# A multiplication that walks its operands by tokens instead of by residues, in an eight-core decoder layer

## The chip, the cores and the metric

The program runs on the 8 NeuronCores of one Trainium2 chip. The batch has 16 sequences; each core works on two of them and nothing passes between the cores. The time is the device time of the slowest core, in microseconds (us). A core has a matrix engine (TensorE, PE in the profile), a vector engine (VectorE, DVE), a scalar engine (ScalarE, ACT), GpSimd (POOL) and SyncE (SP), which each work through their own instructions in order and meet at semaphores.

## What is computed

A decoder layer: a half-step SwiGLU feed-forward network, a mixer of two kinds of attention heads side by side, an output projection, a second half-step network, and a last RMSNorm. Model width 1024, sequence 2048, heads of 64. The change touches one step of the dilated heads. In the reference each of three (window, dilation) branches has its own softmax, and the branches are merged by their denominators:

```
DIL_CONFIGS = ((128, 1), (512, 4), (2048, 16))
def dilated_attention(q, k, v):
    for window, dilation in DIL_CONFIGS:
        o, l = dilated_branch(q, k, v, window, dilation)   # l: log of the softmax denominator
        outs.append(o); lses.append(l)
    wts = jax.nn.softmax(jnp.stack(lses, axis=0), axis=0)
    return jnp.sum(wts[..., None] * jnp.stack(outs, axis=0), axis=0)
```

Merged this way, the result is the sum of the three branches' unnormalised outputs divided by the sum of their three denominators.

## The kernel before

A core works through its two sequences one after the other, each in the stages: feed-forward 1, mixer, output projection, feed-forward 2. In the mixer the 16 half-width heads are taken in eight units: four pairs of dilated heads (u = 0 to 3), then four differential heads (u = 4 to 7). The order of everything in the mixer is written out by a planner in Python (`make_slots`): a list of slots, each with one batch of scores (`dve_mask`, exponentials, values two slots later), and beside it one item of the next unit's input projection with its rotary embedding, and the stages that finish a tile of 512 tokens. Each engine walks the same list of slots, so an engine that is late in one slot is late for all that stands behind it.

A dilated pair has four tiles of 512 tokens. The sums of the outputs X and of the denominators Y of a tile come in two parts. The dilation-16 branch is copied from PSUM (the matmul accumulators) to the buffer `acc` (by ScalarE for X, and VectorE's L1308 for Y). The other two branches are added to it by two VectorE instructions at L1321 into `xy`, a float32 buffer of 128 partitions by two halves of 512: X in half 0, Y in half 1. One slot later ScalarE turns Y into 1/Y (L1093 and L1095: logarithm, then exponential of its negative). Another slot later VectorE multiplies the two halves at L1328 (`dve_tile_mul`) and writes bf16 to `mixB`, from which the output projection reads.

In `xy` the tokens of a tile stand by residue: token t = 16 i + r is at place 32 r + i, since the dilated branches are computed so. `mixB` wants them in the order of tokens, at place t. So L1328 also permutes. It runs 4 times for each of 4 pairs in each of 2 sequences, 32 times in all, each with 512 elements in a partition.

Around it on VectorE stand: the mask multiplications (L1304, bf16, most of 1024 elements), for which the value matmuls (L818, L829) wait; the sine products of the rotary embedding (L1283), for which the rotation bank's next user on TensorE (L713, L765) and GpSimd's sum (L537) wait; L1308 and L1321, which free the accumulator banks for the next tile's value matmuls. On TensorE the large pieces of this stage are the input projections (L689, eight matmuls of 512 columns to an item). On GpSimd, L537 adds the two rotary products; for the queries of dilated heads it reads both float32 inputs with a step of 16 elements, for the others in a row (`rope_src`).

The next use of `xy` waits for the multiplication (semaphore `dve_mul`), and so does the first differential tile of a sequence, whose buffer lies over `xy`; the output projection waits for it too, long afterwards.

Of the kernel before, what the change touches and what calls it, by code (L numbers as in the profile page):

```python
# [12 lines left out]
ALU = mybir.AluOpType  # L13
# [222 lines left out]
def build_nc():  # L236
# [76 lines left out]
    mixB = U16[:, 14336:22528].rearrange("p (s t) -> p s t", s=4)  # L313
# [13 lines left out]
    xy = hb32.rearrange("p (h t) -> p h t", h=2)  # L327
# [10 lines left out]
    def sem(name):  # L338
        return es.enter_context(nc.semaphore(name))
# [24 lines left out]
    dve_acc, dve_mul, dve_d, dve_od, dve_ssd = sem("dve_acc"), sem("dve_mul"), sem("dve_d"), sem("dve_od"), sem("dve_ssd")  # L364
# [960 lines left out]

    def dve_tile_mul(e, tile):
        e.wait_ge(act_nr, tile.k + 1)
        e.tensor_tensor(out=mixB[:, tile.u, tile.t * 512:(tile.t + 1) * 512].rearrange("p (i r) -> p r i", r=16),  # L1328
                        in0=xy[:, 0, :].rearrange("p (r i) -> p r i", r=16),
                        in1=xy[:, 1, :].rearrange("p (r i) -> p r i", r=16), op=ALU.mult).then_inc(dve_mul, 1)  # L1330

    def dve_tile_out(e, b):

# [55 lines left out]
    def dve_attention(e, seq):  # L1389
        for s in SLOTS[seq]:  # L1390
            if s.b is not None and s.b.masked:
                dve_mask(e, s.b)
            if s.item is not None and s.item.u == 0 and s.item.r is not None:
                dve_cosine(e, s.item)
            if s.rot is not None:
                dve_sine(e, s.rot)
            if s.dhb is not None:
                dve_tile_scale(e, s.dhb)
            if s.tt is not None:
                dve_tile_mix(e, s.tt)  # L1400
            if s.ev is not None:
                if s.ev.kind == "d16":
                    dve_tile_y(e, s.avs[-1])
                else:
                    dve_tile_add(e, s.avs[-1])
            if s.mul is not None:
                dve_tile_mul(e, s.mul)
            if s.dpart is not None:
                dve_tile_out(e, s.avs[-1])
            if s.dnorm is not None:  # L1410
                dve_tile_norm(e, *s.dnorm)
# [115 lines left out]
```

## Time and profile before

| | |
|---|---|
| Time, median of 3 runs | 3125.27 us (3123.76 to 3127.62) |
| Profiled execution, its own time | 3150.29 us |
| Span of the profiled core (core 7) | 3148.1 us |
| Spans of the 8 cores | 3113.5 to 3148.1 us |
| Mean granted TensorE clock, core 7 / the highest core | 0.965 / 0.978 of full speed |
| TensorE busy | 2891.9 us (92%) |
| VectorE busy | 1487.5 us (47%) |
| ScalarE busy | 1165.7 us (37%) |
| GpSimd busy | 513.5 us (16%) |
| L1328, 32 instructions | 2329 / 2350 / 4004 ns (least, median, most) |

The profile is one execution, read on its slowest core, whose span lies some 25 us above the median of the timed runs; the cores differ by the clock that TensorE was granted. Busy is the time in which an engine has an instruction at work. The dilated part of the mixer runs from about 585 to 810 us in the first sequence and from about 2130 to 2360 us in the second. A line such as L1328 is a line of the kernel.

### The profile page before, as it was taken

The numbers are of one execution on the slowest core, as the hardware profiler recorded it, in microseconds if no ns is written. First come the engines' busy times: TensorE is split into PE (matmuls) and PEld (weight loads), VectorE is DVE, ScalarE is ACT, GpSimd is POOL, SyncE is SP. The second block draws the span as 40 slices with busy tenths as digits, with TensorE's granted clock in tenths as the row PEclk, the third lists the DMA queues.
The fourth block names the chain that finished last, engine by engine and source line by source line (L and its number), as shares of the span: only waits on it lengthen the run. The fifth ranks groups of instructions, "written<-read, shape, count | busy, mean of one in ns | idle before, by whom it ended". The sixth has DMA issues, their size and how long they took to land.

```text
span 3148.1 us, 53729 instructions; the slowest of 8 cores (3113.5 to 3148.1 us)
## 1 busy us (share of the span) xinstructions
PE 2891.9 (92%) x18192; PEld 1410.5 (45%) x18192; DVE 1487.5 (47%) x2225; ACT 1165.7 (37%) x1862; POOL 513.5 (16%) x576
## 2 busy tenths in 40 slices
PE   4899999888888899999999999988887889999999
PEld 2344444444454444444444444444444454444444
DVE  2345225577556632243254543267775556234235
ACT  3201115566666630110173110166675566201114
POOL 0010010445323000100000100014533320000010
PEclk8899999999999988999999999999999989999999
DMA  6232130111003210320448420301010031122132
GB/s 158 41 54 38 17 54 11 18 15 15 15 15 49 33 40 15 61 41 1 61 123 252 67 41 1 54 14 18 15 19 12 11 55 28 27 44 41 17 54 107
DMA packets 62609, 138.02 MB, mean 44 GB/s; under 512 B 7952, under 2 KB 8080, under 8 KB 62352
## 3 DMA queue, kind: packets, MB, share of 16 engines
q0 software_dynamic: 47232, 86.00, 18.1%
q1 hardware_dynamic: 15120, 48.60, 4.7%
q8 instruction: 160, 2.62, 0.3%
q14 instruction: 97, 0.79, 0.1%
HBM read 203.79 MB, written 16.78 MB: 70 GB/s over the span
## 4 chain that ended last, share of the span: by engine, by line
PE 76%; DVE 10%; issue 7%; ACT 5%; DMA 2%; POOL 0%; DVEq 0%; SPq 0%; ACTq 0%; POOLq 0%
PE pall L614 19%; PE pall L620 19%; PE pall L635 18%; PE pall L689 6%; PE pall L852 3%; PE pall L803 3%; ACT U L1066 2%; DVE U L1283 2%; PE pall L731 1%; PE pall L694 1%; DVE U L1304 1%; PE pall L603 1%; PE pall L818 1%; PE pall L746 1%; DVE o_b L1366 1%
## 5 line engine op out<-in xcount | busy, mean ns | idle before, releaser
L1026 ACT ACTIVATE U<-pall 128x512 f32<-128x512 f32 x352 | 209.9, 597 | 1437.1 <-PE pall L614 1432.7
L614 PE MATMUL pall<-hT,U 128*128 128x512 bf16 x2816 | 687.5, 388 | 17.9 <-ACT U L1026 11.9
L1187 DVE TENSOR_TENSOR U<-U,pall 128x512 bf16<-128x512 f32 x352 | 241.8, 688 | 949.3 <-PE pall L620 906.3
L620 PE MATMUL pall<-hT,U 128*128 128x512 bf16 x2816 | 679.1, 385 | 1.7 <-DVE U L1187 1.7
L635 PE MATMUL pall<-U 128*128 128x512 bf16 x2816 | 625.9, 383 | 0.2 <-DVE x_sb L1178 0.2
L1066 ACT ACTIVATE U<-pall 128x1024 bf16<-128x1024 f32 (+1 forms) x472 | 430.3, 935 | 163.4 <-PE pall L731 121.0
L1178 DVE SCALAR_TENSOR_TENSOR x_sb<-pall,x_sb 128x512 f32<-128x512 f32 x512 | 351.6, 691 | 215.7 <-PE pall L635 197.5
L614 PEld LDWEIGHTS pall<-hT,U 128*128 128x128 bf16 x2816 | 280.0, 100 | 364.8 <-issue 65.1
L620 PEld LDWEIGHTS pall<-hT,U 128*128 128x128 bf16 x2816 | 279.0, 99 | 346.2 <-issue 42.4
L635 PEld LDWEIGHTS pall<-U 128*128 128x128 bf16 x2816 | 275.8, 99 | 330.4 <-issue 30.5
L689 PE MATMUL pall<-hT,U 128*128 128x512 bf16 x1280 | 321.5, 394 | 22.0 <-DVE U L1283 14.3
L1304 DVE TENSOR_TENSOR U<-U,maskb 128x1024 bf16<-128x1024 bf16 (+2 forms) x280 | 221.6, 794 | 205.0 <-ACT U L1066 204.5
L537 POOL TENSOR_TENSOR U<-U 128x512 bf16<-128x512 f32 x128 | 197.2, 1541 | 193.3 <-DVE U L1283 191.7
L803 PE MATMUL pall<-U 128*128 128x129 bf16 x2176 | 182.9, 229 | 27.3 <-DVE hb L1350 16.7
L473 POOL DMA_DIRECT2D U<-ffn_down x88 | 48.3, 552 | 977.8 <-PE pall L635 887.2
L689 PEld LDWEIGHTS pall<-hT,U 128*128 128x128 bf16 x1280 | 117.0, 100 | 166.3 <-issue 57.4
L528 POOL TENSOR_TENSOR U<-junk,U 128x512 f32<-128x512 bf16 x112 | 142.3, 1271 | 300.4 <-ACT junk L1049 299.8
L803 PEld LDWEIGHTS pall<-U 128*128 128x128 bf16 x2176 | 137.7, 102 | 81.3 <-issue 70.1
L464 POOL DMA_DIRECT2D U<-ffn_gate x88 | 47.9, 545 | 756.4 <-PE pall L614 716.4
L731 PE MATMUL pall<-U 64*128 64x512 bf16 (+3 forms) x640 | 120.1, 371 | 14.7 <-ACT U L1066 14.6
L1283 DVE TENSOR_TENSOR U<-pall,U 128x512 f32<-128x512 f32 x128 | 87.6, 685 | 70.7 <-PE pall L713 69.1
L603 PE MATMUL pall<-ident,hb 128*128 128x128 bf16 x768 | 65.7, 235 | 59.5 <-DVE hb L1161 59.5
(95 smaller groups left out, 2123.4 us busy)
## 6 DMA issues: line engine op xcount, KB each, us to landing
U<-ffn_gate POOLq DMA_DIRECT2D x88, 256.0 KB, 6.7
U<-ffn_up POOLq DMA_DIRECT2D x88, 256.0 KB, 7.7
U<-ffn_down POOLq DMA_DIRECT2D x88, 256.0 KB, 8.3
x_sb<-x SPq DMA_DIRECT2D x32, 512.0 KB, 14.5
y<-U SPq DMA_DIRECT2D x32, 512.0 KB, 3.5
U<-w_in POOLq DMA_DIRECT2D x48, 256.0 KB, 3.7
U<-x SPq DMA_DIRECT2D x16, 512.0 KB, 3.5
U<-w_out POOLq DMA_DIRECT2D x16, 256.0 KB, 12.3
```

Source lines behind the costliest of these rows:

```text
L537: e.tensor_tensor(out=rope_dst(it), in0=rope_src(t1b[:, k, :], it), in1=rope_src(t2b[:, k, :], it), op=ALU.add).then_inc(pool_add, 1)
L614: ins = e.matmul(pb[k], lhsT=wg_r[:, c % NWG, dc, :], rhs=hT[:, dc, ts], start=dc == 0, stop=dc == 7)
L620: ins = e.matmul(pb[2 + k], lhsT=wu_r[:, c % NWG, dc, :], rhs=hT[:, dc, ts], start=dc == 0, stop=dc == 7)
L635: ins = e.matmul(pb[4 + yi % 4], lhsT=aT[:, cc % 8, b * 128:(b + 1) * 128], rhs=wd_r[:, cc % 6, dh * 512:(dh + 1) * 512], start=cc == grp[ ...
L689: ins = e.matmul(bank, lhsT=w[:, dc, :], rhs=hT[:, dc, tq * 512:(tq + 1) * 512], start=dc == 0, stop=dc == 7)
L731: ins = e.matmul(pb[2 * kp + c][:, 0:w], lhsT=K[ps, b.m * 128:(b.m + 1) * 128], rhs=Q[ps, b.t * 512 + b.c0:(b.t + 1) * 512], start=True, s ...
L803: ins = e.matmul(out, lhsT=P[:, c, j * 128 - b.c0:(j + 1) * 128 - b.c0], rhs=Vd[b.u % 2][:, b.m, 0:129], start=b.m == 0 and (j == 0 or (j ...
L1026: e.activation(out=sg[:, k, :], in_=pb[k], func=AF.Silu).then_inc(act_silu, 1)
L1066: e.activation(out=PT[:, b.n % 4, :, lo:hi], in_=pall[:, 2 * kp:2 * kp + 2, lo:hi], func=AF.Exp, scale=0.125).then_inc(act_e, 1)
L1178: e.scalar_tensor_tensor(out=xs, in0=pb[4 + yi % 4], scalar=0.5, in1=xs, op0=ALU.mult, op1=ALU.add).then_inc(dve_y, 1)
L1187: e.tensor_tensor(out=aT[:, c % 8, tq * 512:(tq + 1) * 512], in0=sg[:, k, :], in1=pb[2 + k], op=ALU.mult).then_inc(dve_aT, 1)
L1304: e.tensor_tensor(out=v, in0=v, in1=m, op=ALU.mult).then_inc(dve_m, 1)
```

## The change

The same 512 products are computed, from the same places in `xy` to the same places in `mixB`. What changes is the order in which the instruction goes through them. Before, the pattern walks residue by residue (`p r i`, i innermost): both inputs are read in a row (float32, step 4 bytes), and the output is written with a step of 16 bf16 elements, 32 bytes. Now it walks token by token (`p i r`, r innermost): the output is written in a row (step 2 bytes), and both inputs are read with a step of 32 float32 elements, 128 bytes.

```diff
--- before.py
+++ after.py
@@ -1325,9 +1325,9 @@
 
     def dve_tile_mul(e, tile):
         e.wait_ge(act_nr, tile.k + 1)
-        e.tensor_tensor(out=mixB[:, tile.u, tile.t * 512:(tile.t + 1) * 512].rearrange("p (i r) -> p r i", r=16),
-                        in0=xy[:, 0, :].rearrange("p (r i) -> p r i", r=16),
-                        in1=xy[:, 1, :].rearrange("p (r i) -> p r i", r=16), op=ALU.mult).then_inc(dve_mul, 1)
+        e.tensor_tensor(out=mixB[:, tile.u, tile.t * 512:(tile.t + 1) * 512].rearrange("p (i r) -> p i r", r=16),
+                        in0=xy[:, 0, :].rearrange("p (r i) -> p i r", r=16),
+                        in1=xy[:, 1, :].rearrange("p (r i) -> p i r", r=16), op=ALU.mult).then_inc(dve_mul, 1)
 
     def dve_tile_out(e, b):
```

No instruction is added, removed or moved on any engine, and no wait changes. On VectorE the 32 instructions of L1328 stand at the same places as before; only their access patterns differ.

## Rows read from the trace of the kernel before

**Rows 1.** The profile's page: TensorE's busy line, and the chain by engine.
```profile
PE 2891.9 (92%) x18192; PEld 1410.5 (45%) x18192; DVE 1487.5 (47%) x2225; ACT 1165.7 (37%) x1862; POOL 513.5 (16%) x576
...
PE 76%; DVE 10%; issue 7%; ACT 5%; DMA 2%; POOL 0%; DVEq 0%; SPq 0%; ACTq 0%; POOLq 0%
```

**Rows 2.** Busy time by stretch: two head pairs of the dilated stage (us, counts; clock).
```profile
604.00:660.00 56.00, 47.82 (x494) 23.94 (x494) 43.18 (x43) 37.86 (x56) 25.89 (x20) 0.97 0.14 20
660.00:715.00 55.00, 46.95 (x489) 23.49 (x486) 42.47 (x43) 37.72 (x56) 25.35 (x20) 0.97 0.10 15
```

**Rows 3.** Groups by line and shape, VectorE (busy us, mean ns, idle before).
```profile
L1328 DVE TENSOR_TENSOR U<-hb 128x512 bf16<-128x512 f32 x32 | 82.0, 2562 | 0.0
...
L1380 DVE TENSOR_TENSOR hbt<-hb,sz 128x512 bf16<-128x512 f32 x16 | 11.0, 690 | 7.1 <-ACT sz L1102 6.9 <-issue 0.2
```

**Rows 4.** Instructions in order, VectorE, 670 to 686 us (start, duration; idle before).
```profile
670.53 2.35 DVE L1328 TENSOR_TENSOR U<-hb 128x512 bf16<-128x512 f32 x1
672.50 1.46 DVE L1304 TENSOR_TENSOR U<-U,maskb 128x1024 bf16<-128x1024 bf16 x1
673.88 0.68 DVE L1283 TENSOR_TENSOR U<-pall,U 128x512 f32<-128x512 f32 x1
...
675.96 1.29 DVE L1321 TENSOR_TENSOR hb<-pall,U 128x512 f32<-128x512 f32 x2
...
680.52 2.36 DVE L1328 TENSOR_TENSOR U<-hb 128x512 bf16<-128x512 f32 x1
682.50 0.89 DVE L1304 TENSOR_TENSOR U<-U,maskb 128x1024 bf16<-128x1024 bf16 x1
685.46 0.69 DVE L1304 TENSOR_TENSOR U<-U,maskb 128x1024 bf16<-128x1024 bf16 x1 [2.07 <-ACT U L1066]
```

**Rows 5.** Instructions in order, TensorE, 671 to 685 us.
```profile
671.90 1.89 PE L689 MATMUL pall<-hT,U 128*128 128x512 bf16 x8
674.71 0.38 PE L713 MATMUL pall<-junk,perm 128*128 128x512 bf16 x1 [0.92 <-DVE U L1283]
...
677.50 0.41 PE L818 MATMUL pall<-U 128*64 128x128 bf16 x8 [0.91 <-DVE hb L1321]
...
684.11 0.41 PE L818 MATMUL pall<-U 128*64 128x128 bf16 x8
```

**Rows 6.** Instructions in order, VectorE, 703 to 709 us.
```profile
703.36 4.00 DVE L1328 TENSOR_TENSOR U<-hb 128x512 bf16<-128x512 f32 x1
707.00 0.88 DVE L1304 TENSOR_TENSOR U<-U,maskb 128x1024 bf16<-128x1024 bf16 x1
707.80 0.68 DVE L1308 COPY U<-pall 128x512 f32<-128x512 f32 x1
```

**Rows 7.** Instructions in order, TensorE, 708 to 714 us.
```profile
708.73 0.41 PE L818 MATMUL pall<-U 128*64 128x128 bf16 x8 [2.08 <-DVE U L1308]
...
710.68 2.96 PE L689 MATMUL pall<-hT,U 128*128 128x512 bf16 x8
```

**Rows 8.** Instructions in order, GpSimd: a step of one, and of sixteen elements.
```profile
612.97 1.27 POOL L537 TENSOR_TENSOR U<-U 128x512 bf16<-128x512 f32 x1
...
703.22 1.95 POOL L537 TENSOR_TENSOR U<-U 128x512 bf16<-128x512 f32 x1
```

**Rows 9.** Instructions in order, VectorE, at the stage's change from dilated to differential.
```profile
808.34 2.33 DVE L1328 TENSOR_TENSOR U<-hb 128x512 bf16<-128x512 f32 x1
810.78 0.20 DVE L1345 RECIPROCAL rr<-pall 128x6 f32<-128x6 f32 x1
```

**Rows 10.** Instructions in order, TensorE, same place.
```profile
812.48 1.07 PE L803 MATMUL pall<-U 128*128 128x129 bf16 x16 [1.46 <-DVE hb L1350]
```

**Rows 11.** Busy time by stretch, with the granted clock: 709 to 711 us.
```profile
709.00:711.00 2.00, 1.63 (x20) 0.78 (x16) 1.50 (x3) 1.55 (x3) 0.90 (x1) 0.62 0.00 0
```

**Rows 12.** The chain of waits in order of time: first slow projection of six.
```profile
654.82 3.56 PE pall L689 x8
```

**Rows 13.** Instructions in order, TensorE: last slow projection of six.
```profile
2314.84 3.02 PE L689 MATMUL pall<-hT,U 128*128 128x512 bf16 x8
```

## The prediction

> **What bounds the kernel now.** I read the page first. TensorE is busy for 92% of the span and has 76% of the chain that ended last; VectorE has 10% of that chain [rows 1]. The whole of the change lies in one VectorE instruction, L1328, so the next view was the groups by line and shape: L1328 ran 32 times, 2562 ns on average, 82.0 us in all, never after an idle stretch [rows 3]. Beside it in the same view stands L1380, which also reads 512 float32 elements from each of two sources in on-chip memory and writes 512 bf16 elements, all in a row: 690 ns. So the permutation is what costs, about 1.7 us of each L1328.
>
> How much of this is on the path is decided where it stands. In the dilated stage TensorE is busy for some 47 to 48 us of each head pair's 55 to 56, VectorE for 42 to 43 [rows 2]: TensorE leads, but about 8 us a pair are its gaps. The instructions in order show which gap belongs to which L1328. The four of a pair stand in three situations:
>
> The first of a pair (at 670.53) lies in a full VectorE queue: mask product, sine product, mask, sine, the two additions follow without a pause [rows 4]. TensorE meanwhile waits 0.92 us for the sine product and then 0.91 us for the additions [rows 5]. This one is on the path in full.
>
> The second and third (at 680.52, and one more alike some 10 us later) do not hold TensorE up. After the second, the mask product ends at 682.50 + 0.89 = 683.39, and VectorE then has nothing until 685.46, when ScalarE's exponentials come [rows 4]; the value matmuls that need that mask begin at 684.11 with no wait marked [rows 5]. What is saved here turns into VectorE idle time.
>
> The fourth stands among the next pair's first instructions. At 703.36 it takes 4.00 us and the mask product and the copy L1308 begin only at 707.00 and 707.80 [rows 6]; TensorE has sat idle for 2.08 us when L1308 lets it go on at 708.73 [rows 7]. The 4.00 us are not the instruction's own: GpSimd's L537 runs from 703.22 for 1.95 us [rows 8], and 4.00 less the overlap of 1.81 is 2.19. VectorE waited for the memory port that both use, then ran. In each sequence the last fourth stands at the change to the differential heads; there the reciprocals wait for its end (808.34, then 810.78) and TensorE waits 1.46 us for the copies behind them [rows 9, 10].
>
> **What the new walk costs.** The write in a row saves; the reads with a step of 128 bytes cost. No VectorE instruction of this trace reads with a step, so I bound it. From below: reads with a step are free, 0.69 us as for L1380 [rows 3]. From above, on the side of no loss: a read with a step costs what the write with a step costs now, 2.35 us [rows 4]; if the two inputs have to pay one after the other, it is 0.69 + 2 x 1.66 = 4.0 us. Between them lies one row of the same kind on another engine: GpSimd's L537 reads two float32 inputs with a step of 16 elements (64 bytes) in 1.95 us, and reads them in a row in 1.27 us [rows 8]. That is 0.68 us for 512 elements of two inputs. I take this surcharge: 0.69 + 0.68 = 1.37 us. It is the nearest row, since both inputs are read with a step there and neither engine's address step is short.
>
> The Trainium skill (GPSIMD Engine Reference, section 7, Performance pitfalls for Q7 kernels) says that GpSimd's reads with an inner step over 8 bytes cost half as much again per element. This trace agrees for GpSimd: 1.95 to 1.27 is 1.54 [rows 8]. Applied as a ratio to VectorE's 0.69 us it would give 1.06 us instead of 1.37, some 5 us less in the sum below.
>
> **The sum.** From the start of L1328 to the end of the mask product behind it there are now 682.50 + 0.89 - 680.52 = 2.87 us [rows 4]. With 1.37 us for the first, 0.69 for the mask product alone, and the overlap of about 0.08 between neighbours, it is 1.98. So 0.89 us are saved at each place that is on the path. The tail of the stepped write, which makes the mask product 0.89 long instead of 0.69, is in this number.
>
> First of a pair: 4 pairs x 2 sequences = 8 places x 0.89 = 7.1 us. TensorE's idle time there is 0.92 + 0.91 [rows 5], enough to take it; before the first of these two gaps TensorE is at L689 until 673.79, so it cannot gain more than 0.92 there, and the second follows from the same queue.
>
> Fourth of a pair: again 8 places x 0.89 = 7.1 us. Where GpSimd holds the port at the start, the 1.81 us remain and only the run behind them shrinks. The two of them at the change of heads save about 0.98 of a gap of 1.46 [rows 10]; I leave them at 0.89.
>
> Second and third: 16 instructions, nothing.
>
> The clock: just behind the fourth one's gap the granted clock falls (0.62 on average from 709 to 711 us, that is, part of it at 1.2 GHz of 2.4 [rows 11]), and the next eight matmuls of L689 take 2.96 us instead of 1.89 [rows 5, 7]. There are six such projections, 3.56 us the first, 3.02 the last [rows 12, 13], together 7.3 us over 6 x 1.89. All follow TensorE's longest gaps. The gap shrinks from 2.1 to some 1.2 us and does not go; I count half of the 7.3, 3.6 us.
>
> GpSimd's products are released earlier at the port; they wait mostly for others, so I count nothing. There is no added wait, instruction or transfer.
>
> Sum: 7.1 + 7.1 + 3.6 = 17.8 us. Against the profiled execution's own 3150.3 us this gives 3132.5. That execution lies 25 us above the median of the timed runs, by its slow core's clock; the places are the same in every execution, so I take the same 17.8 us from 3125.3: 3107.5, rounded to 3107 us, 0.6% less.
>
> **Rivals.**
>
> Reads as dear as the write. If a step of 128 bytes costs VectorE what a step of 32 bytes costs it in the output, L1328 stays near 2.35 us and the time near 3125 us. For it: each element still lies in another place, only on the input side. Against it: the written elements are 2 bytes and the read ones 4, and GpSimd's surcharge is 0.68 us, not 1.66. The same outcome follows if the saving is real but something else takes it at the on-path places, for instance ScalarE's exponentials coming no earlier; the rows at 670 us speak against that, since the queue there has no idle entry.
>
> The two inputs pay one after the other (slower). Then L1328 takes 4.0 us, 1.66 more. The on-path places lose 16 x 1.66 = 26.6 us. The slack behind the second and third is used up: behind the second the mask product would end at 685.05, 0.94 us after TensorE wants it at 684.11, so 16 x 0.94 = 15 us more. Together 42 us: 3167 us. It decides as soon as L1328 exceeds 2.35 us; at 2.7 us the loss would already be 16 x 0.35 = 5.6. For it: two stepped streams now stand where one did. Against it: GpSimd reads two with a small surcharge. The Trainium skill (Advanced Engine Details and Errata, section Memory Cachelines) says that on-chip memory is kept in 16-byte lines and that an access pays when it does not get at least two hits from a line. By that rule the old write pays once and the new walk pays on both inputs, which speaks against this change; no row here tells whether two inputs pay together or in turn.
>
> Free reads. If only the write pays, L1328 takes 0.69 us: 1.58 saved at 16 places is 25 us, and with all of the clock's 7.3 it is 33 us: 3093 us. This is the forecast's own lower end.
>
> **How the numbers follow.** Forecast, with surcharges from nothing to about 1.3 us: 0.70. Reads as dear, or the saving taken by another wait: 0.18. Slower: 0.12. A difference of under 0.2%, 6 us, can't be told from no change. The forecast's own range is 3093 to 3118. The range of 8 in 10 leaves out the slower case and the last bit of the free one: 3095 to 3128. Faster 0.70, same 0.18, slower 0.12.
>
> **What would show it.** In the changed kernel's profile: L1328's usual duration (1.37 us if right; under 0.8 free reads; 2.3 or 4 the rivals); the mask product behind it back at 0.69 us; the 0.92 us gap before L713 gone and L1308's gap down to some 1.2 us; the head pair shorter than 55 us by 2 us or more; the idle entries of L1304 behind the second and third longer by 0.9; fewer or shorter slow projections. The prediction would be wrong if L1328 fell and the pair's length did not, or if the slow projections stayed or grew in number as gaps move.

## The result and the profile after

The changed kernel takes 3093.49 us (median of 4 runs, 3091.48 to 3096.77); the kernel before, with one more run beside it, 3126.44 us. The ratio is 0.990 (95% interval 0.9885 to 0.9915): about 33 us, or 1.0%, faster. In some executions the cores of a die have a lower clock and take some per cent longer; here and below, ratios use only the others. The prediction said 3107 us, 18 less, in a range of 3095 to 3128. The sign was right, the gain was almost twice the forecast, and the median lies 1.5 us under the range.

The page after, the lines that answer to [rows 1]:

```profile
span 3090.6 us, 53729 instructions; the slowest of 8 cores (3082.9 to 3090.6 us)
...
PE 2856.8 (92%) x18192; PEld 1403.1 (45%) x18192; DVE 1440.1 (47%) x2225; ACT 1165.4 (38%) x1862; POOL 504.2 (16%) x576
...
PE 78%; DVE 9%; issue 6%; ACT 4%; DMA 2%; POOL 0%; DVEq 0%; SPq 0%; ACTq 0%; POOLq 0%
```

VectorE is busy for 47 us less. By the groups, L1328 has 38 us less (82.0 us in [rows 3], 43.7 now), and the 1024-wide mask products L1304, which nobody changed, 14 us less (164.7 before, 150.5 now); the two groups come to more than 47, since the records of neighbours overlap. That second number is the key to what the prediction missed.

L1328 itself, the view of one line (duration in ns least/median/most, first and last start), after:

```profile
L1328 DVE TENSOR_TENSOR U<-hb x32: 1115/1150/2770, 615.0 to 2301.1; 128x512 bf16<-128x512 f32 x32
```

1.15 us instead of 2.35. The new walk did what it says.

Where the time went is best seen in the length of the dilated stage from the start of its first L1328 to the start of its last, since little else moves (between 2 and 3 us, told at the end). Two rows of the same view, core 0, first sequence, before and then after:

```profile
L1328 DVE TENSOR_TENSOR U<-hb x16: 2327/2354/3996, 613.7 to 805.8; 128x512 bf16<-128x512 f32 x16
```

```profile
L1328 DVE TENSOR_TENSOR U<-hb x16: 1126/1156/2759, 614.4 to 792.2; 128x512 bf16<-128x512 f32 x16
```

That is 192.1 against 177.8 us; in the second sequence 193.4 against 178.7. Together 29.0 of the 29.8 us by which this core's spans differ (3116.3 and 3086.5). Medians over the eight cores: 192.7 and 193.4 before, 178.1 and 180.3 after, 27.7 us less. Everything below is told in this stage length. From core to core it scatters by some 2 us before and under 2 us after, and in e4 and e6 below by 3 to 6.5 us.

On VectorE, core 7 after, one head pair (answers to [rows 4] and [rows 6]):

```profile
665.74 1.13 DVE L1328 TENSOR_TENSOR U<-hb 128x512 bf16<-128x512 f32 x1
666.78 0.69 DVE L1304 TENSOR_TENSOR U<-U,maskb 128x1024 bf16<-128x1024 bf16 x1
...
674.65 1.17 DVE L1328 TENSOR_TENSOR U<-hb 128x512 bf16<-128x512 f32 x1
676.61 0.69 DVE L1304 TENSOR_TENSOR U<-U,maskb 128x1024 bf16<-128x1024 bf16 x1 [0.79 <-ACT U L1066]
...
685.04 1.15 DVE L1328 TENSOR_TENSOR U<-hb 128x512 bf16<-128x512 f32 x1
...
688.22 0.69 DVE L1304 TENSOR_TENSOR U<-U,maskb 128x1024 bf16<-128x1024 bf16 x1 [1.43 <-ACT U L1066]
...
696.95 2.77 DVE L1328 TENSOR_TENSOR U<-hb 128x512 bf16<-128x512 f32 x1
699.65 0.67 DVE L1304 TENSOR_TENSOR U<-U,maskb 128x1024 bf16<-128x1024 bf16 x1
...
716.91 1.17 DVE L1328 TENSOR_TENSOR U<-hb 128x512 bf16<-128x512 f32 x1
```

The starts give the pair's four intervals. Before, the same pair's third place and the next pair's first are not in the rows above; they are:

```profile
690.91 2.34 DVE L1328 TENSOR_TENSOR U<-hb 128x512 bf16<-128x512 f32 x1
...
694.10 1.23 DVE L1304 TENSOR_TENSOR U<-U,maskb 128x1024 bf16<-128x1024 bf16 x1 [0.33 <-ACT U L1066]
...
725.90 2.36 DVE L1328 TENSOR_TENSOR U<-hb 128x512 bf16<-128x512 f32 x1
```

| interval, core 7 | before | after | difference |
|---|---|---|---|
| first to second | 9.99 | 8.91 | -1.08 |
| second to third | 10.39 | 10.39 | 0 |
| third to fourth | 12.45 | 11.91 | -0.54 |
| fourth to next first | 22.54 | 19.96 | -2.58 |

On TensorE the same pair after (answers to [rows 5] and [rows 7]; the bracket is the idle time before and who ended it):

```profile
668.83 0.38 PE L713 MATMUL pall<-junk,perm 128*128 128x512 bf16 x1
...
671.63 0.41 PE L818 MATMUL pall<-U 128*64 128x128 bf16 x8 [0.91 <-DVE hb L1321]
...
701.17 0.41 PE L818 MATMUL pall<-U 128*64 128x128 bf16 x8 [0.94 <-DVE U L1308]
...
702.24 0.39 PE L765 MATMUL pall<-ident,U 128*128 128x128 bf16 x4
702.77 1.89 PE L689 MATMUL pall<-hT,U 128*128 128x512 bf16 x8
```

The wait before L713 is gone, the one for the additions (L1321) stayed at 0.91, L1308's went from 2.08 to 0.94 us, and the projection behind it takes 1.89 us instead of 2.96. Before, TensorE also waited ahead of L765 there; that wait is gone too:

```profile
710.16 0.59 PE L765 MATMUL pall<-ident,U 128*128 128x128 bf16 x4 [0.37 <-DVE U L1283]
```

### The profile page after: what moved, and what is told of

Same layout as the page of the kernel before. It is cut to its first block, busy times and chain, and to the rows that moved or that the text cites. A ratio compares the mean times of both kernels' runs of the same rounds, so it can differ in the third digit from the quotient of the medians.

```text
span 3090.6 us, 53729 instructions; the slowest of 8 cores (3082.9 to 3090.6 us)
## 1 busy us (share of the span) xinstructions
PE 2856.8 (92%) x18192; PEld 1403.1 (45%) x18192; DVE 1440.1 (47%) x2225; ACT 1165.4 (38%) x1862; POOL 504.2 (16%) x576
## 4 chain that ended last, share of the span: by engine, by line
PE 78%; DVE 9%; issue 6%; ACT 4%; DMA 2%; POOL 0%; DVEq 0%; SPq 0%; ACTq 0%; POOLq 0%
PE pall L614 19%; PE pall L620 19%; PE pall L635 18%; PE pall L689 6%; PE pall L852 3%; PE pall L803 3%; ACT U L1066 2%; PE pall L694 2%; PE pall L731 1%; DVE U L1283 1%; PE pall L818 1%; PE pall L603 1%; PE pall L746 1%; DVE o_b L1366 1%; PE pall L765 1%
## 5 line engine op out<-in xcount | busy, mean ns | idle before, releaser
L614 PE MATMUL pall<-hT,U 128*128 128x512 bf16 x2816 | 677.6, 384 | 17.3 <-ACT U L1026 11.4
L620 PE MATMUL pall<-hT,U 128*128 128x512 bf16 x2816 | 667.6, 380 | 1.2 <-DVE U L1187 1.2
L635 PE MATMUL pall<-U 128*128 128x512 bf16 x2816 | 616.9, 379 | 0.2 <-DVE x_sb L1178 0.2
L1178 DVE SCALAR_TENSOR_TENSOR x_sb<-pall,x_sb 128x512 f32<-128x512 f32 x512 | 351.3, 690 | 207.1 <-PE pall L635 191.7
L689 PE MATMUL pall<-hT,U 128*128 128x512 bf16 x1280 | 316.9, 389 | 20.6 <-DVE U L1283 14.3
L1304 DVE TENSOR_TENSOR U<-U,maskb 128x1024 bf16<-128x1024 bf16 (+2 forms) x280 | 203.6, 730 | 229.5 <-ACT U L1066 229.0
L537 POOL TENSOR_TENSOR U<-U 128x512 bf16<-128x512 f32 x128 | 194.6, 1520 | 173.3 <-DVE U L1283 172.8
L689 PEld LDWEIGHTS pall<-hT,U 128*128 128x128 bf16 x1280 | 115.7, 99 | 161.0 <-issue 49.1
L528 POOL TENSOR_TENSOR U<-junk,U 128x512 f32<-128x512 bf16 x112 | 136.0, 1215 | 299.6 <-ACT junk L1049 299.5
L852 PE MATMUL pall<-U 128*128 128x512 bf16 x512 | 117.2, 382 | 2.4 <-DVE U L1386 1.5
```

The source lines that it names most:

```text
L537: e.tensor_tensor(out=rope_dst(it), in0=rope_src(t1b[:, k, :], it), in1=rope_src(t2b[:, k, :], it), op=ALU.add).then_inc(pool_add, 1)
L614: ins = e.matmul(pb[k], lhsT=wg_r[:, c % NWG, dc, :], rhs=hT[:, dc, ts], start=dc == 0, stop=dc == 7)
L620: ins = e.matmul(pb[2 + k], lhsT=wu_r[:, c % NWG, dc, :], rhs=hT[:, dc, ts], start=dc == 0, stop=dc == 7)
L635: ins = e.matmul(pb[4 + yi % 4], lhsT=aT[:, cc % 8, b * 128:(b + 1) * 128], rhs=wd_r[:, cc % 6, dh * 512:(dh + 1) * 512], start=cc == grp[ ...
L689: ins = e.matmul(bank, lhsT=w[:, dc, :], rhs=hT[:, dc, tq * 512:(tq + 1) * 512], start=dc == 0, stop=dc == 7)
L852: ins = e.matmul(pb[yi % 4], lhsT=mix_of(j)[:, b * 128:(b + 1) * 128], rhs=wout[:, j, dh * 512:(dh + 1) * 512], start=j == OUT_ORDER[0], s ...
```

## The experiments

Four groups: which of the four places gives the time (e1 to e5), whether it is the length of the work or the kind of access (e6 to e8), what GpSimd has to do with it (e9 to e11), and an attempt to go further (e12). Stage lengths are medians over eight cores, first and second sequence, of one profiled execution each; e2's are over four cores each. "Sum less" is rounded for itself.

| kernel | stage, us | sum less than before | ratio to before (95%) |
|---|---|---|---|
| before | 192.7, 193.4 | | |
| new walk everywhere | 178.1, 180.3 | 27.7 | 0.990 (0.9885 to 0.9915) |
| e1, first place only | 188.2, 188.7 | 9.2 | 0.9982 (0.9939 to 1.0025) |
| e2, second only | 193.8, 192.6 | -0.3 | 1.0024 (0.9987 to 1.0062) |
| e3, third only | 191.4, 191.7 | 3.0 | 1.0016 (0.9977 to 1.0055) |
| e4, fourth only | 187.9, 186.3 | 11.9 | 0.9957 (0.9919 to 0.9994) |
| e5, all but the second | 177.7, 180.3 | 28.1 | 0.9898 (0.988 to 0.9915) |
| e6, new walk twice | 192.0, 192.0 | 2.1 | 0.9987 (0.9977 to 0.9998) |
| e7, all in a row | 177.8, 177.8 | 30.5 | 0.9896 (0.9874 to 0.9917) |
| e8, one input stepped | 179.4, 180.7 | 26.0 | 0.9907 (0.9889 to 0.9925) |
| e9, before, short L528 | 181.7, 182.2 | 22.1 | 0.991 (0.9878 to 0.9942) |
| e10, new walk, short L528 | 175.8, 176.0 | 34.2 | 0.9869 (0.984 to 0.9897) |
| e11, GpSimd walks too | 177.5, 178.5 | 30.1 | 0.9916 (0.9894 to 0.9939) |
| e12, fourth later | 178.2, 180.1 | 27.8 | 0.9906 (0.9889 to 0.9922) |

**e1 to e4: one place at a time.** The edit, with 0, 1, 2 or 3 for the tile:

```diff
     def dve_tile_mul(e, tile):
         e.wait_ge(act_nr, tile.k + 1)
+        walk = "p i r" if tile.t == 0 else "p r i"
-        e.tensor_tensor(out=mixB[...].rearrange("p (i r) -> p r i", r=16), ...
+        e.tensor_tensor(out=mixB[...].rearrange("p (i r) -> " + walk, r=16), ...
```

> The new walk for the first tile's multiplication of each pair alone, 8 of 32. By places (read from the two traces: from the projection before the first one to the additions' release TensorE took 5.60 us before and 4.52 after): 1.08 us x 8 = 8.7 us less than before, some 3117.5. Rival, equal shares (each of the 32 brings what the next one does): a quarter of the 33 us, 8.2 less; this run alone doesn't tell them apart, the next three do.

> The new walk for the second tile's multiplication alone, 8 of 32. By places: VectorE waits for ScalarE right behind it, so nothing, within 1.5 us of before. Equal shares: 8.2 us less.

> The new walk for the third tile's multiplication alone, 8 of 32. By places: the mask product behind it no longer meets GpSimd's cosine product (1.23 us down to 0.69), and the additions come 0.54 us earlier, 8 x 0.54 = 4.3 us less. By the recorded prediction's reading (slack behind it): nothing. Equal shares: 8.2 less.

> The new walk for the fourth tile's multiplication alone, 8 of 32. By places: 2.6 us at each of the six between pairs (1.1 of the gap, 1.1 of the slow projection behind it, 0.4 of the next gap) and about 1.2 at each of the two before the differential heads: 18 us less than before, some 3108; no projection over 2.5 us is left. If the clock's fall hangs on something else than this gap: about 11 less. Equal shares: 8.2 less. With the three others the sum should be about 31 of the 33 us.

The whole times of these four scatter too much to tell 4 us from 9. The stage lengths tell the places apart: 9.2 us for the first place (8.7 expected), 3.0 for the third (4.3), 11.9 for the fourth. Equal shares, 8.2 us each, falls: 3.0 and 11.9 are not the same.

The second place brings nothing. The profiled execution of e2 ran at a granted clock of 0.88 to 0.89 on average, but on each core one of the two stages stands at 0.96 to 0.98, as before: the first on cores 2, 3, 6 and 7, the second on the others. Those stages took 193.8 and 192.6 us, and the interval from the second L1328 to the third is 10.36 us in the first pair, the same as before. By the whole time, too, 8.2 us less (a ratio of 0.9974) lies outside e2's interval.

The fourth's 18 us had counted the two before the differential heads, whose gain falls behind the end of the stage; the six inside it were to give 15.6. By intervals (medians over the cores) these six did give 15.6 us, but the intervals from the first to the third place grew by some 2 us, since slow projections turned up there. The expectation that none would be left failed: on core 7 of e4 the stage still has them at 728.0 (3.60 us), 782.0 (2.79, an L694) and 2239.97 (2.54). Those at 728.0 and 2239.97 stand behind the waits of the first place, which the old walk still makes there. In e3 likewise the third places gave 5.4 us by intervals, and the fourth ones grew by 1.8.

**e5: all but the second.** The same line with `"p i r" if tile.t != 1 else "p r i"`.

> The new walk for all but the second tile's multiplication, 24 of 32. The dilated stage from its first multiplication to its last took 178 and 180 us in the two sequences with all 32, 193 before; with the first alone it is 4.8 shorter, with the third alone 1.7, with the fourth alone 5 to 7, which leaves some 3 of 28 us over both sequences open. By places: 178 and 180, the second brings nothing and the open rest comes of the others together. Rival: the second brings the rest, 180 and 182.

178 and 180 us, what the new walk has everywhere. The second place brings nothing, as predicted. The 3.6 us by which three single places (24.1) miss the whole (27.7) do not come from it. They go with the slow projections: the whole change leaves none or one in the stages of a core, e1 leaves 4 to 6 and e4 2 to 4.

**e6: the new walk, done twice.**

```diff
+        if tile.k > 0:
+            e.wait_ge(dve_mul, tile.k)
+        e.tensor_tensor(out=U16[:, 12288:12800], in0=xy[:, 0, :]..., in1=xy[:, 1, :]..., op=ALU.mult)
         e.tensor_tensor(out=mixB[...], ...).then_inc(dve_mul, 1)
```

> The new walk everywhere, but each multiplication is done twice, once into a spare buffer: some 1.06 + 1.13 = 2.2 us at the place, as long as the old one with its tail. If only the length of VectorE's work at the place counts, the stage is back at 192 to 194 us, with the slow projections, and the whole near before. Rival: the stepped write costs more than its own length (it holds the memory port against GpSimd, or disturbs others), then it stays clearly under, 188 or less.

The stage is back at 192 us (single cores between 189.4 and 195.9), and the whole at 3123.7 against 3127.8 of before. On TensorE, core 3, the gaps around the fourth place are back as well (1.13 and 2.09 before):

```profile
647.03 0.38 PE L765 MATMUL pall<-ident,U 128*128 128x128 bf16 x4 [1.13 <-DVE U L1283]
652.56 0.41 PE L818 MATMUL pall<-U 128*64 128x128 bf16 x8 [1.99 <-DVE U L1308]
```

So at the fourth place the stepped write did no harm beyond its length: some 2.1 us of VectorE's time cost the same there, whatever they are spent on. At the first place length is not all. The interval from first to second place in the second pair is 9.38 us (median over the cores), against 9.99 before and 8.91 with the new walk: less than half of the loss is back. VectorE and GpSimd, core 3, at the first place of a pair:

```profile
672.02 0.69 DVE L1304 TENSOR_TENSOR U<-U,maskb 128x1024 bf16<-128x1024 bf16 x1
```

```profile
671.13 2.59 POOL L528 TENSOR_TENSOR U<-junk,U 128x512 f32<-128x512 bf16 x1 [1.69 <-ACT junk L1049]
```

The mask product behind the multiplication takes 0.69 us and not 1.46 [rows 4]; here GpSimd's L528 is the one that gets longer. Over the whole stage a rest of some 2 us is left, within the scatter of the cores.

**e7 and e8: what each side of the walk costs.**

```diff
# e7: leaves out the permutation
-                        in0=xy[:, 0, :].rearrange("p (r i) -> p i r", r=16),
-                        in1=xy[:, 1, :].rearrange("p (r i) -> p i r", r=16), ...
+                        in0=xy[:, 0, :],
+                        in1=xy[:, 1, :], ...
# e8: reads one input in a row, so that products join the wrong denominators
-                        in1=xy[:, 1, :].rearrange("p (r i) -> p i r", r=16), ...
+                        in1=xy[:, 1, :].rearrange("p (i r) -> p i r", r=16), ...
```

> The permutation is left out of the multiplication: both inputs and the output in a row (the tokens of the dilated heads then stand in the wrong order). L1328 at 0.69 us by the row of L1380. By places the 0.45 us less bring nothing at the first, second and third place, where another wait ends last now, and 0.45 at the fourth: 8 x 0.45 = 3.6 us less than with the new walk. Rival: it is proportional, 33 us x 0.45 / 1.2 = 12 less.

> Only the first input is read with a step of 128 bytes, the second and the output in a row (the products then join wrong denominators). If both inputs are read side by side, L1328 stays at 1.13 to 1.15 us; if they pay in turn, it is halfway, about 0.92 us. The time as with the new walk or up to 2 us less.

The view of one line, e7 and then e8:

```profile
L1328 DVE TENSOR_TENSOR U<-hb x32: 674/684/2350, 617.8 to 2304.3; 128x512 bf16<-128x512 f32 x32
```

```profile
L1328 DVE TENSOR_TENSOR U<-hb x32: 1025/1038/2677, 618.9 to 2307.0; 128x512 bf16<-128x512 f32 x32
```

0.68 us in a row, 1.04 with one input stepped, 1.15 with both, 2.35 with the output stepped. The first stepped input costs 0.35 us and the second only 0.11. The forecast for e8 named 1.13 to 1.15 for side by side and 0.92 for in turn; 1.04 is the middle between them, so neither picture holds by itself, and how two stepped inputs share their cost stays open. The stepped reads here are of float32 and the stepped write is of bf16; no run tells the part of the element's size from that of reading or writing. In time, e8 brings nothing (the stages together 1.7 us longer). e7 takes 0.3 and 2.5 us off the stage, where 2.7 were expected within it (six of the eight fourths at 0.45): the permutation's remaining price is a few us, not the 12 of a proportional share. Of the 2.5, the slow projection that the new walk still has in the second sequence makes up about 1.5: e7 has none.

**e9 and e10: GpSimd's cosine product cut short**, in the kernel before and in the new one.

```diff
     def pool_cosine(e, it):
+        n = 16 if it.u <= 4 else 512
-        e.tensor_tensor(out=t1b[:, k, :], in0=qraw[:, k, :], in1=CS[:, 0, tq * 512:(tq + 1) * 512],
+        e.tensor_tensor(out=t1b[:, k, 0:n], in0=qraw[:, k, 0:n], in1=CS[:, 0, tq * 512:tq * 512 + n],
```

> The kernel before, with GpSimd's cosine product (L528) cut to 16 of its 512 columns for the items of the dilated pairs and of the first differential head (the rest of those columns is left out). In the kernel before the mask products beside L528 took 1.46 us at the first place and 1.23 at the third, instead of 0.69. If L528 and the old L1328 together are what lengthens them, the mask product behind the first multiplication falls to 0.9 us and the stage from 193 by 8 x 0.5 / 2 to 8 x 1.0 / 2, to 189 to 191 us. Rival: the masks wait for something else, and the stage stays at 193.

> The same cut in the kernel with the new walk. If part of the 28 us came from the port, the two kernels with the short L528 lie closer together: this one stays at 177 to 180 us of stage, within 1 us of the new walk alone, and the difference of the two is some 20 us over both sequences instead of 28. Rival: the port has no part in it, the difference stays 28.

This is the run that changed the picture. (Both kernels leave out 496 of the 512 columns of these products.) Without touching L1328, shortening a GpSimd instruction takes 22.1 us off the stages, more than the 4 to 8 expected. And the difference that the new walk makes falls from 27.7 to 12.1 us (expected: 20). By intervals, core 3, first sequence, second pair, e9 and e10: 9.66 and 9.65, 10.40 and 10.39, 11.18 and 11.17, 20.05 and 18.91. With the short L528 the first place, and the third of the first three pairs, no longer depend on L1328. The fourth does, by 1.14 us, and so does the third of the last pair (7.79 and 6.70). VectorE and TensorE of e9, core 3, at the first place:

```profile
665.30 2.33 DVE L1329 TENSOR_TENSOR U<-hb 128x512 bf16<-128x512 f32 x1
667.26 0.89 DVE L1305 TENSOR_TENSOR U<-U,maskb 128x1024 bf16<-128x1024 bf16 x1
```

```profile
669.14 0.38 PE L714 MATMUL pall<-junk,perm 128*128 128x512 bf16 x1
```

The multiplication is as long as before, the mask product behind it takes 0.89 us as expected instead of 1.46, and TensorE's wait ahead of the rotation (L713, here L714) is gone. So at the first place, and the third of three pairs, the new walk brought what it brought through L528: behind the old L1328 a mask product met L528 at the port. (9.66 is more than the new walk's 8.91 since L1328 itself starts earlier in e9 and e10: the mask product ahead of it takes 0.77 us, and 1.52 in the kernels with the whole L528.) One rival is not excluded: the cut also takes work from GpSimd. TensorE waits for GpSimd in neither kernel's list of waits, which speaks for the port, but no run keeps L528's work and takes it off the port.

The two collisions can be read off. At the first place before, the mask product behind L1328 took 1.46 us [rows 4]; after, 0.69 (the row at 666.78). At the third place before, L528 takes 1.92 us instead of 1.15, and the mask product at 694.10, which starts while it runs, 1.23 us:

```profile
692.86 1.92 POOL L528 TENSOR_TENSOR U<-junk,U 128x512 f32<-128x512 bf16 x1 [4.59 <-ACT junk L1049]
```

and after, GpSimd, core 7, is done before that mask product comes at 688.22 for 0.69 us:

```profile
686.98 1.15 POOL L528 TENSOR_TENSOR U<-junk,U 128x512 f32<-128x512 bf16 x1 [4.59 <-ACT junk L1049]
```

**e11: GpSimd's sum walks by tokens too.**

```diff
+        if by_residue(it):
+            e.tensor_tensor(out=rope_dst(it).rearrange("p r i -> p i r"),
+                            in0=t1b[:, k, :].rearrange("p (i r) -> p i r", r=16),
+                            in1=t2b[:, k, :].rearrange("p (i r) -> p i r", r=16), op=ALU.add)...
```

> The new walk, and the same turn in GpSimd's sum (L537) of the dilated queries: inputs in a row, output with a step of 128 bf16 elements, 256 bytes. If GpSimd's stepped write is cheap, L537 goes from 1.94 to about 1.3 us, VectorE's wait for the port at the fourth place from 1.6 to about 1.0, and the whole is 4 to 5 us faster than the new walk alone. If a stepped write is as dear for it as for VectorE, L537 is 2.5 us or more and the whole 4 us slower or worse.

GpSimd is like VectorE in this: the stepped write is dearer than the stepped reads. The view of one line (L538 is the turned instruction there):

```profile
L538 POOL TENSOR_TENSOR U<-U x32: 2463/2476/3998, 560.5 to 2222.6; 128x512 bf16<-128x512 f32 x32
```

2.48 us with the output stepped, against 1.95 with both inputs stepped [rows 8] and 1.27 in a row. Even so the stage did not grow: 177.5 and 178.5 us, 2.4 less than with the new walk alone, and L1328 was never longer than 1.48 us there, so it no longer waited at the fourth place. The loss lies ahead of the stage, where the first pair's queries are projected and TensorE waits in this chain. TensorE, core 0, the new walk alone and then e11:

```profile
569.33 0.38 PE L713 MATMUL pall<-junk,perm 128*128 128x512 bf16 x1 [1.38 <-DVE U L1283]
```

```profile
569.12 0.38 PE L718 MATMUL pall<-junk,perm 128*128 128x512 bf16 x1 [1.91 <-DVE U L1288]
```

The first L1328 of a core starts at 617.7 us instead of 614.7 (medians over the cores). The whole runs of e11, 3098.6 to 3100.8 us, lie above the new walk's 3091.5 to 3096.8, which were taken beside other runs of the kernel before; the intervals of the two ratios overlap. So "4 us slower or worse" did not come in the stage; for the whole it is likely and not shown.

**e12: the fourth multiplication two slots later.**

```diff
-                mine[g].ev, mine[g + 1].ln, mine[g + 2].mul = tile, tile, tile
+                mine[g].ev, mine[g + 1].ln = tile, tile
+                mine[g + (4 if tile.t == 3 and tile.u < 3 else 2)].mul = tile
```

> The new walk, and the fourth multiplication of the first three pairs two slots later in the planner (6 of 32). In the kernel with the new walk the fourth still takes 2.77 us, 1.6 of it for GpSimd's L537 at the port, and TensorE waits 0.94 us for L1308 behind it. If the place sets the price, L1308 comes some 1.1 us earlier, the multiplication then falls before a mask product that waits 0.9 us for ScalarE, and each of the six places brings about 1.2 us: the interval from fourth to next first, counted from the release of L1308, shrinks so, the whole is 7 us under the new walk, some 3087 against a 3126 of before (ratio 0.988). Rival: the mask product that now stands there waits for the same port as long, and then another port wait comes later: no change, 0.990.

No gain: 178.2 and 180.1 us. L1308 no longer holds TensorE, but the mask product that now follows the multiplication meets L537, and TensorE waits for the sine product instead. VectorE and TensorE, core 3 (lines are one higher there):

```profile
650.58 1.51 DVE L1329 TENSOR_TENSOR U<-hb 128x512 bf16<-128x512 f32 x1
652.01 2.44 DVE L1305 TENSOR_TENSOR U<-U,maskb 128x1024 bf16<-128x1024 bf16 x1
```

```profile
655.32 0.38 PE L766 MATMUL pall<-ident,U 128*128 128x128 bf16 x4 [1.52 <-DVE U L1284]
```

The rival came true: the port wait went to the neighbour. No version tried is measurably faster than the changed kernel and computes the same.

## Why the prediction was right, and where it was not

**The places.** That L1328 counts at the first and the fourth place of a pair and not at all at the second was right (e1, e2, e4, e5). That it counts nothing at the third was wrong (e3).

**L1328's duration.** Predicted 1.37 us, measured 1.15. The surcharge of GpSimd's stepped reads, 0.68 us, was too high for VectorE, which pays 0.47; the ratio of 1.54 would have given 1.06, nearer. The Trainium skill (Advanced Engine Details and Errata, section Memory Cachelines) says that an access to a different 16-byte line each time pays. For the reads this trace agrees, 1.15 against 0.68 us. What the prediction drew from it, one payment for the old write and two for the new reads, and so a change for the worse, did not come: 1.15 us against 2.35. The rival built beside it, two inputs paying in turn at the price of the write, did not come either: both inputs together cost 0.47 us.

**The first place.** 0.89 us predicted; core 7's intervals in the first sequence give 1.37, 1.08, 1.20 and 1.19. The step that failed is the 2.87 us from the start of L1328 to the end of the mask product: it was read at the second place, where the mask product took 0.89, and used at the first, where it took 1.46 and the stretch was 3.43 us. With the new walk that stretch is 1.73. The row stood in [rows 4] and its 1.46 was not asked about.

**The third place.** Predicted nothing; it gave 0.54 us for each of three pairs and 1.09 for the last pair of a sequence (7.79 us to the fourth before, 6.70 after). The prediction read the slack behind the second place and gave it to the third unread. The row at 694.10, 1.23 us with an idle time of only 0.33 before it, would have said that this place has little slack and a neighbour at the port.

**The fourth place.** 0.89 us predicted. The gap before L818 shrank by 1.14 and the 0.37 us before the next L765 went too, which makes 1.5 without the clock.

**The clock.** Half of 7.3 us predicted. Between the first and the last L1328 of the two sequences the kernel before has 4 to 7 undivided projections (L689, L694) of over 2.1 us on a core, together 4.4 to 7.6 us above 1.89 each; the changed kernel has none or one, 0 to 1.6 us. So some 5 us came back (by the medians, 6.3 and 1.5), most of it. The reason given, the gap ahead of the projection, was only partly right. On core 3 of the kernel before, a gap of 2.09 us has a projection at full pace behind it:

```profile
654.29 0.41 PE L818 MATMUL pall<-U 128*64 128x128 bf16 x8 [2.09 <-DVE U L1308]
...
656.21 1.89 PE L689 MATMUL pall<-hT,U 128*128 128x512 bf16 x8
```

In e9, core 3, it is the same at 1.92 us, while on core 4 of that run the same gap (1.93 us) is followed by a projection of 3.11:

```profile
701.73 0.41 PE L819 MATMUL pall<-U 128*64 128x128 bf16 x8 [1.92 <-DVE U L1309]
...
703.33 1.89 PE L690 MATMUL pall<-hT,U 128*128 128x512 bf16 x8
```

What else decides whether the clock falls was not settled.

**The sum.** First sequence of core 7, where the stage went from 193.6 to 177.7 us: 4.8 from the first places, 2.7 from the third, 8.4 from the three fourths inside it, 15.9 in all. The second sequence gave 12.9 there, since one slow projection stayed. Behind the last fourth of a sequence come another 1.2 us (from the last L1328 to the first sum of the differential heads, L1373, 9.3 us before and 8.1 after on core 0), 2.4 in both. That is some 31 of the 33 us; the rest is within the scatter of the runs.

The port between GpSimd's L528 and the mask products had no term in the prediction's sum ("I count nothing"). By e9 and e10, 15.6 of the stage's 27.7 us hang on L528 being long, slow projections included.

That the measured time meets the 3093 us of the rival "free reads" is luck. Its reads at no price did not come (L1328 1.15 us, not under 0.8), and its gain of 1.58 us at 16 places was not there; the 33 us came from more places, from the neighbours at the port and from the clock.

## What to carry to other kernels

When an instruction permutes, find out which side of it may be stepped: here VectorE paid 0.47 us for stepped float32 reads and 1.67 for a stepped bf16 write, GpSimd 0.68 and 1.21. When two engines share a memory port, an instruction's price is not its duration alone but also what its end then meets: read every row behind each of its places, and ask of any that is longer than its kind's shortest (1.46 and 1.23 against 0.69) who was at the port. An instruction made dearer can cost nothing in the stage looked at and still cost ahead of it, where it stands in a chain (e11). Places that look alike in a table need each their own row.

## What the runs showed of the hardware

- VectorE, 512 products of two float32 inputs into bf16: 0.68 us in a row, 1.04 with one input at a step of 128 bytes, 1.15 with both, 2.35 with the output at a step of 32 bytes.
- With the stepped write the next VectorE instruction starts 0.38 us before the end that the record gives (670.53 + 2.35 against 672.50), and where no GpSimd instruction is near it takes 0.2 us longer itself (0.89 against 0.69 at 682.50); with stepped reads the overlap is 0.09 (665.74 + 1.13 against 666.78).
- GpSimd, the sum of two float32 inputs into bf16: 1.27 us in a row, 1.95 with inputs at a step of 64 bytes, 2.48 with the output at a step of 256 bytes.
- A VectorE instruction with two inputs in on-chip memory that starts beside a GpSimd one took nearly the rest of the latter's time more: L1328 2.77 us instead of 1.15, starting 0.15 us after an L537 of 1.97. It goes the other way too: L528 2.59 us instead of 1.15, starting while a multiplication ran (e6).
- GpSimd's L528, 1.15 us, some eight times a head pair and never on TensorE's list of waits, cost the kernel before about as much as the stepped write: cutting it short gave 0.991, the new walk 0.990, both together 0.987.
- TensorE's clock fell behind a gap of about 2 us in most cases and not in all: behind 1.93 us eight matmuls of 512 columns took 3.11 us on one core of e9, behind 1.92 us 1.89 on another.
